# A mixture-of-experts block: the last stage folded into the experts, with the tokens' rows in DRAM

**Trace summary.** One profiled execution on the slowest core, in us unless ns is written; L12 is line 12 of the kernel. 1 busy time (PEld: TensorE's weight loads), 2 busy tenths in 40 slices (PEclk: granted clock), 3 DMA queues, 4 the chain that ended last, 5 costly groups with the idle time before them and its releaser, 6 DMA issues.

```text
span 1206.9 us, 31312 instructions
## 1 busy us (share of the span) xinstructions
PE 1142.8 (95%) x13792; PEld 873.9 (72%) x13792; DVE 556.0 (46%) x1054; ACT 279.3 (23%) x561; POOL 261.9 (22%) x330
## 2 busy tenths in 40 slices
PE   4799999999999999999996999999999999999985
PEld 1699988888888888788875677777777766565642
DVE  1765554343187888866585222222222222222217
ACT  3842111121265666632320000000000000000004
POOL 0000000000220000000003444644545534333220
PEclk9899999999999999999998999999999999999998
DMA  9739854444377777362078999999999999999958
GB/s 376 276 141 320 297 182 134 151 141 148 101 253 236 167 178 158 106 216 74 36 322 314 391 414 414 413 413 412 413 412 411 414 412 414 413 412 410 410 216 323
DMA packets 96155, 345.31 MB, mean 286 GB/s; under 512 B 18563, under 2 KB 47091, under 8 KB 68371
## 3 DMA queue, kind: packets, MB, share of 16 engines
q1 hardware_dynamic: 75107, 312.04, 68.0%
q10 hardware_dynamic: 11696, 14.44, 4.1%
q0 software_dynamic: 9216, 16.82, 3.8%
HBM read 310.18 MB, written 35.14 MB: 286 GB/s over the span
## 4 chain that ended last, share of the span: by engine, by line
PE 37%; DMA 9%; SPq 7%; DVE 3%; issue 1%; POOL 0%; DVEq 0%; POOLq 0%
PE p_layers L2292 19%; PE p_layers L2318 9%; SPq L2071 7%; DMA slot<-in_w_gate_up 5%; DMA ahead<-in_w_gate_up 3%; PE p_y L2094 3%; PE p_y L2096 2%; PE p_y L2095 2%; DVE x L2573 1%; PE p_turn L1823 1%; PE p_turn L1833 1%; DMA arena<-h_rows,arena 1%; DMA raw<-y_rows 0%; DMA y_rows<-arena 0%; DVE x L2561 0%
## 5 line engine op out<-in xcount | busy, mean ns | idle before, releaser
L1917 POOL DMA_INDIRECT arena<-h_rows,arena x96 | 98.9, 1030 | 186.3 <-PE p_layers L2292 159.5
L2213 ACT ACTIVATE arena<-p_layers 128x384 f32<-128x384 f32 x32 | 15.7, 492 | 494.1 <-PE p_layers L2292 494.1
L2241 DVE TENSOR_TENSOR arena<-arena,p_layers 128x384 f32<-128x384 f32 x32 | 17.7, 554 | 240.4 <-ACT arena L2213 240.4
L2292 PE MATMUL p_layers<-slot,xt 128*32 128x256 f32 x2208 | 122.9, 379 | 3.2 <-DMA slot<-in_w_gate_up 3.1
L2161 POOL DMA_INDIRECT y_rows<-arena x96 | 95.7, 997 | 107.1 <-DVE arena L2258 82.8
L2292 PEld LDWEIGHTS p_layers<-slot,xt 128*32 128x32 f32 x2208 | 82.7, 110 | 41.1 <-DMA slot<-in_w_gate_up 4.5
L2094 PE MATMUL p_a<-tokens_high,half_high 128*128 128x512 f32 (+1 forms) x272 | 101.8, 374 | 0.2 <-DVE half_low L707 0.2
L2095 PE MATMUL p_a<-tokens_low,half_high 128*128 128x512 f32 (+1 forms) x272 | 100.9, 371 | 0.0
L2096 PE MATMUL p_a<-tokens_high,half_low 128*128 128x512 f32 (+1 forms) x272 | 100.8, 371 | 0.0
L2292 PE MATMUL p_layers<-raw,xt 128*32 128x256 f32 x1632 | 92.5, 384 | 6.6 <-DVE xt L2226 4.4
L2292 PEld LDWEIGHTS p_layers<-raw,xt 128*32 128x32 f32 x1632 | 63.1, 111 | 34.1 <-DMA raw<-in_w_gate_up 7.8
(11 more groups left out here) (394 smaller groups left out, 2172.7 us busy)
## 6 DMA issues: line engine op xcount, KB each, us to landing
slot<-in_w_gate_up SPq DMA_DIRECT2D x46, 1024.0 KB
raw<-in_w_gate_up SPq DMA_DIRECT2D x34, 1024.0 KB
ahead<-in_w_gate_up SPq DMA_DIRECT2D x32, 1024.0 KB, 22.0
slot<-in_w_down SPq DMA_DIRECT2D x26, 1024.0 KB
raw<-in_w_ada SPq DMA_DIRECT2D x24, 1024.0 KB, 7.8
arena<-in_w_gate_up SPq DMA_DIRECT2D x16, 1024.0 KB
ahead<-in_w_down SPq DMA_DIRECT2D x16, 1024.0 KB, 21.7
raw<-in_w_down SPq DMA_DIRECT2D x14, 1024.0 KB
```

The lines of the kernel that those rows point to most:

```text
L1917: pool.indirect_dma_start(s.xg[n % 2][:, b * SLICE:(b + 1) * SLICE], None, slices, bass.IndirectOffsetOnAxis(ap=s.token[:, b, n:n + 1], ax ...
L2292: last = pe.matmul(first_sums[quad(g), b, :], x.xt[n % 2][:, k, b, :], weights[:, r, 2 * g * ES:2 * (g + 1) * ES], start=(k == 0), stop=(k ...
```

**Starting point.**

- median of 3 runs: 1209.29 us (1208.72 to 1211.7)
- the profiled execution: 1208.8 us, span 1206.9 us
- TensorE busy: 1142.8 us, 95%
- DVE, ACT, GpSimd busy: 556.0, 279.3, 261.9 us (46%, 23%, 22%)
- GpSimd's gathers (L1917) and scatters (L2161): 98.9 and 95.7 us, 96 of each
- expert weights: 192 loads of 1024 KB (some 201 MB)
- HBM: 286 GB/s over the span, 410 to 414 in most slices of the experts

**Computes.**

```python
def hierarchical_moe(h2, w_rg, w_re, w_gate, w_up, w_down):
    lg = (h2 @ w_rg).astype(jnp.float32)
    pg = jax.nn.softmax(lg, axis=-1)
    g_sel = jnp.argmax(lg, axis=-1)
    le = (h2 @ w_re).astype(jnp.float32).reshape(n, N_GROUPS, EXPERTS_PER_GROUP)
    le_sel = jnp.take_along_axis(le, g_sel[:, None, None], axis=1)[:, 0]
    top_w, top_i = lax.top_k(jax.nn.softmax(le_sel, axis=-1), TOP_K)
    top_w = top_w / jnp.sum(top_w, axis=-1, keepdims=True)
    gate = top_w * jnp.take_along_axis(pg, g_sel[:, None], axis=1)
    eid = g_sel[:, None] * EXPERTS_PER_GROUP + top_i
...
    def expert_block(args):
        xb, e = args
        return (jax.nn.silu(xb @ w_gate[e]) * (xb @ w_up[e])) @ w_down[e]
...
        x = x + gt1 * y
        h2 = modulate(rmsnorm(x, g_norm2[i]), sh2, sc2)
        moe = hierarchical_moe(h2.reshape(b * n, d), ...).reshape(b, n, d)
        x = x + gt2 * moe
    return rmsnorm(x, g_final)
```

**Change tried.**

- The stage before the experts no longer modulates rows. It stores each stream row as a record, four quarters of 256 channels with the row's inverse root beside each, to `x_rows`. DVE modulates a record after it was gathered.
- The gate of every place in the lists is made there too, by one more pair of list products on TensorE, after the token lists.
- Experts are taken one from each group in turn, so a token's two experts are at least four steps apart. The first expert's step adds its gated result to the gathered stream row and scatters that to the output. The second gathers that row from the output over its stream row, adds its own result, norms, scales with the final gain and scatters again. A factor from the list (`fin`) chooses between the two; places that are not a second expert's have an index beyond the bound, and nothing is moved for them. The output is filled with the input rows by one DRAM to DRAM copy during the attention.
- The step of DVE and ACT for an expert's result runs two experts behind instead of one; TensorE adds the squares of a row's four quarters by a matmul in the middle of the first layer.
- The last stage is gone. The place of the first four tiles' rows in SBUF becomes a ninth weight slot, loaded while the last tiles are still mixed.

```diff
-SLOTS = 8
-FIRST_SLOT = 5
+SLOTS = 9
+FIRST_SLOT, X_SLOT = 5, 8
...
+                for b in range(2):
+                    sp.wait_ge(h_out[b], 16 * EARLY // 2)
+                sp.wait_ge(routed, EARLY)
+                load_part(sp, a, s.x_slot, s.loaded[X_SLOT], X_SLOT)
...
+def expert(n):
+    return (n % NG) * EPG + n // NG
...
         @block.gpsimd
+            def gather_z(n):
+                e = expert(n)
+                pool.wait_ge(scattered[n % NG], 16 * BLOCKS * (n // NG))
+                for b in range(BLOCKS):
+                    pool.indirect_dma_start(row_of(n, b), None, out_slices, bass.IndirectOffsetOnAxis(ap=s.row[:, b, e:e + 1], axis=0),
+                                            bounds_check=GROUPS * N - 1, oob_is_err=False).then_inc(z_in[n % NG], 16)
+            def gather_x(n):
+                if n >= TURNS_OF_X:
+                    m = n - TURNS_OF_X
+                    pool.wait_ge(scattered[m % NG], 16 * BLOCKS * (m // NG + 1))
+                for b in range(BLOCKS):
+                    gather(pool, a, s, n, b)
...
             for n in range(NE):
+                pool.wait_ge(x_turned, BLOCKS + n)
+                if n >= NG:
+                    gather_z(n)
                 if n + 2 < NE:
-                    pool.wait_ge(x_turned, BLOCKS + n)
-                    gather(pool, a, s, n + 2, 0)
+                    gather_x(n + 2)
...
-                if n >= 1:
-                    scatter(n - 1)
-            scatter(NE - 1)
+                if n >= 2:
+                    scatter(n - 2)
+            scatter(LAST - 1)
+            scatter(LAST)
...
         @block.scalar
+            def whole(n):
+                for b in range(BLOCKS):
+                    squares(n, b)
+                mix_gains(n)
+                roots(n, 0)
...
         @block.vector
+            def modulate(n, b):
+                c.add(stt(s.hx[:, b, :], row_of(n, b), s.xg[n % TURNS_OF_X][:, b, SLICE:SLICE + 1], s.scale2_slices, ALU.mult, ALU.mult))
...
-                    dve.tensor_tensor(x.y[n % 2][:, b * SLICE:(b + 1) * SLICE], sums[:, b, :], x.gate2_slices[:], ALU.mult).then_inc(y_ok, 1)
+                c.step(stt(s.ty[:, b, :], sums[:, b, :], s.gate[:, b, e:e + 1], x.gate2_slices[:], ALU.mult, ALU.mult))
+                tt(row_of(n, b), row_of(n, b), s.ty[:, b, :], ALU.add).then_inc(y_ok, 1)
+            def end_rows(n, k):
+                b0, b1 = rounds(n)[k]
+                e = expert(n)
+                r, w, half, root = (v[:, n % 2, b0:b1] for v in (x.rstd, x.tmp, x.half, x.root))
+                dve.wait_ge(rooted, 2 * (n + k + 1))
+                c.step(dve.reciprocal(r, root))
+                c.step(tt(w, r, r, ALU.mult))
+                c.step(tt(w, w, half, ALU.mult))
+                c.step(stt(r, w, 1.5, r, ALU.add, ALU.mult))
+                c.step(tt(r, r, s.fin[:, b0:b1, e], ALU.mult))
+                c.step(tt(r, r, s.open[:, b0:b1, e], ALU.add))
+                dve.wait_ge(gained, 1 + BLOCKS * (n + 1))
+                for b in range(b0, b1):
+                    stt(row_of(n, b), row_of(n, b), x.rstd[:, n % 2, b:b + 1], gains_of(n)[:, b, :], ALU.mult, ALU.mult).then_inc(scaled, 1)
...
             for n in range(NE):
+                if n >= 2:
+                    for b in range(BLOCKS):
+                        add_y(n - 2, b)
                 if n + 1 < NE:
                     turn_x(n + 1)
+                if n >= 2:
+                    end_rows(n - 2, 0)
                 hidden(n)
-                if n >= 1:
-                    move_y(n - 1)
...
+            for b in range(BLOCKS):
+                add_y(LAST - 1, b)
+            add_y(LAST, 0)
+            end_rows(LAST - 1, 0)
+            add_y(LAST, 1)
+            end_rows(LAST, 0)
+            add_y(LAST, 2)
+            end_rows(LAST, 1)
+            end_rows(LAST, 2)
...
         @block.tensor
+            def add_squares(n, k):
+                b0, b1 = rounds(n)[k]
+                pe.wait_ge(squared, BLOCKS * n + b1)
...
+                pe.matmul(squares_sum(n, k), s.quads, x.ss[:, n % 2, b0:b1], start=True, stop=True).then_inc(summed, 1)
...
                     last.then_inc(used, 1)
+                    if c == 0 and n >= 2:
+                        add_squares(n - 2, 0)
...
-def finish(t, a, s, x, q):
```

More of the change, by code:

```diff
@@ L1430, in _ @@
                 sp.wait_ge(mixed, NT + 1)
[L1431 to L1435, removed]
+                for i in range(FIRST_SLOT, X_SLOT):
+                    load_part(sp, a, s.last_slots[i - FIRST_SLOT], s.loaded[i], i)
+                sp.wait_ge(added, 2 * NT + 1)
                 load_chunk(sp, a, s.raw[1], s.loaded[0], 0, 2)
@@ L1609, in norm_x @@
                     newton(dve, c, rstd[:, 2, one], ss[:, 2, one], tmp[:, 2, one], D, n=1)
[L1610 to L1627, removed]
+                    dve.tensor_copy(s.x_rec[:, n, :, SLICE:REC], rstd[:, 2, one].unsqueeze(2).to_broadcast([P, GROUPS, REC - SLICE])).then_inc(scaled2, 1)
                 def move_x(n):
@@ L1777, in _ @@
                     step(tt(s.gates[:, k, :], den[:], lower[:], ALU.mult))
+                gates = s.gates[:].rearrange("p k i -> p (k i)")
+                step(dve.tensor_copy(pieces[:, 0, :], gates))
+                step(tt(piece_rest[:], gates, pieces[:, 0, :], ALU.subtract))
+                step(dve.tensor_copy(pieces[:, 1, :], piece_rest[:]))
+                step(tt(piece_rest[:], piece_rest[:], pieces[:, 1, :], ALU.subtract))
+                step(dve.tensor_copy(pieces[:, 2, :], piece_rest[:]))
+                for d in range(3):
+                    tt(code[:, :, d, :], one_e.rearrange("p (u e) -> p u e", e=NE), pieces[:, d, :].unsqueeze(2).to_broadcast([P, 2 * NT, NE]),
+                       ALU.mult).then_inc(coded, 1)
+                dve.wait_ge(placed, 5)
+                parts = [p_y[0][:, 1, d * NE:(d + 1) * NE] for d in range(3)]
+                step(dve.tensor_copy(rowf[:], parts[0]))
+                step(tt(rowf[:], rowf[:], parts[1], ALU.add))
+                tt(listed[:, 0, :], rowf[:], parts[2], ALU.add).then_inc(listed_ok, 1)
+                dve.wait_ge(placed, 6)
+                step(dve.tensor_copy(s.gate, p_y[1][:, 1, 0:BLOCKS * NE].rearrange("p (b e) -> p b e", b=BLOCKS)))
             @block.tensor
@@ L1905, in _ @@
                 stay_awake(pe, p_y[0][:, 0, :], s.ident[:], AWAKE_LIST)
+                pe.wait_ge(coded, 7)
+                for u in range(2 * NT):
+                    last = pe.matmul(p_y[0][:, 1, 0:3 * NE], match[:, u, :], code[:, u].rearrange("p d e -> p (d e)"), start=(u == 0), stop=(u == 2 * NT - 1))
+                last.then_inc(placed, 1)
+                pe.wait_ge(listed_ok, 4)
+                for b in range(BLOCKS):
+                    for g in range(GROUPS):
+                        last = pe.matmul(p_y[1][g * QUAD:(g + 1) * QUAD, 1, b * NE:(b + 1) * NE], s.ident[:, b * QUAD:(b + 1) * QUAD], listed[:, 0, :],
+                                         start=(b == 0), stop=(b == BLOCKS - 1))
+                last.then_inc(placed, 1)
 def keep_part(s, name):
@@ L1927, in list_rows @@
     c.step(dve.tensor_scalar(wrap, rowf, -float(N), -float(N), ALU.is_ge, ALU.mult))
-    c.step(dve.scalar_tensor_tensor(token, rowf, 2.0 * N, wrap, ALU.add, ALU.add))
-    c.step(dve.tensor_scalar(row, rowf, 2.0 * N, None, ALU.add))
+    c.step(dve.tensor_scalar(x.over_row[:], rowf, 2.0 * N, None, ALU.add))
+    c.step(dve.scalar_tensor_tensor(rowf, rowf, 2.0 * N, wrap, ALU.add, ALU.add))
+    c.step(dve.tensor_copy(x.over_token[:], rowf))
+    c.step(dve.tensor_copy(x.over_fin[:], digits[:, 2 * n:3 * n]))
+    c.step(dve.scalar_tensor_tensor(rowf, x.over_fin[:], -float(N), rowf, ALU.mult, ALU.add))
+    c.step(dve.tensor_scalar(x.over_z[:], rowf, float(N), None, ALU.add))
 class ExpertTiles:
@@ L1953, in __init__ @@
         self.p_h, self.p_list = self.p_hl[:, 0, :].rearrange("p (k q) -> p k q", k=KE), self.p_hl[:, 1, :]
+        self.p_ss = self.p_hl[:, 0, 0:2 * BLOCKS].rearrange("p (w b) -> p w b", w=2)
         self.over_work = t.sb("over_work", [P, D])
-        self.gate2, self.gate2_slices = t.sb("gate2_rows", [P, D]), t.sb("gate2_slices", [P, SLICE])
+        self.gate2_slices = t.sb("gate2_slices", [P, SLICE])
+        self.eps = t.sb("eps6", [P, 2])
+        self.ss, self.root, self.half, self.rstd, self.tmp = (t.sb(n, [P, 2, BLOCKS]) for n in ("ss6", "root6", "half6", "rstd6", "tmp6"))
 class OverTables:
-    STEPS = 92
+    STEPS = 95
     def __init__(self, s, x):
@@ L2127, in used_by, with rounds, row_of, squares_sum @@
         return place[n, c] + 1
+    def rounds(n):
+        return [(0, BLOCKS)] if n < LAST else [(b, b + 1) for b in range(BLOCKS)]
+    def row_of(n, b):
+        return s.xg[n % TURNS_OF_X][:, b, 0:SLICE]
+    def squares_sum(n, k):
+        return x.p_layers[:, k, 0:1] if n == LAST else x.p_ss[:, n % 2, :]
+    def gains_of(n):
+        return s.hx if n == LAST else s.gains_mixed
     with nc.Block() as block:
```

(142 more changed lines are left out.)

411 lines of the change are left out of this document (167 added, 244 removed).

**Forecast.** TensorE and the DMA engines were both taken to be at their limit in the experts, so every byte moved costs time. 1209 - 20 + 11 - 5 + 1 = 1196, said as 1197 us for small waits, 8 in 10 between 1184 and 1212.

**Outcome.** The edit cost 0.97% of the run time.

The changed kernel takes 1221.55 us (median of 4 runs, 1216.92 to 1223.52), the kernel before 1209.65 us: a ratio of 1.0097, with a 95% interval of 1.0076 to 1.0117. It is slower by about 12 us, where 1197 us was forecast.

A forecast was written before the change was run, and what follows sets the result against it.

The forecast's parts named there:

- The second gather's bytes: Expert stage: second experts gather their token's row from the output, half a set of gathers more in the DMA stream, +11 us.
- The ninth slot: Weight ring: a ninth slot brings 2.1 MB of loads forward into the idle stretch at 600 us, -5 us.
- The end: After the last expert: 30 us of last stage removed, 10 us of longer chain before the last scatter added, net -20.
- The lists: Before the first expert: longer gate lists, less the last tile's modulation that goes away, about +1 us.
- The strongest rival: Experts: GpSimd's nine indirect transfers pace each at 17.3 us instead of 16.1, about 1228 us; chance of slower overall 0.15.

**Why the prediction was wrong.**

The forecast was 1197 us, from a sum of four terms: the last stage gone, less a longer chain behind the last expert (-20), the second gather's bytes (+11), the ninth slot (-5), longer lists (+1). The kernel took 1221.55 us. **The main cause of the slowdown is a transfer that was in none of the four: the copy of the input rows into the output, 4.2 MB from DRAM to DRAM, issued in the middle of the attention.** With this copy moved to the mixing stage and nothing else altered, the kernel took 1212.13 us, 9.4 us less; with this copy alone put into the kernel before, that took 6.6 us more (1216.54 us). The copy is not the whole of the miss: with it moved, the kernel is still 2.2 us slower than the kernel before, where the forecast had it 12 us faster. Of that rest, the larger parts are the rate at which the experts' DMA ran (some 7 us, cause open) and the end (5.4 us).

- **The step that failed: the copy had no term in the sum.** The sum covers the experts, their lists, the early slot and the end; of the attention it says nothing, and so the copy counted as free. But SyncE loads the attention's bias tables and its rows while it runs, and before, DVE waits for no bias table. With 4.2 MB more on the DMA engines from 425 us on, SyncE took 18.2 us instead of 2.6 to issue four loads, the bias tables behind them were issued 15.7 us later, and a load of query and key rows landed after 23.2 us instead of 7.7. Packets of 2 KB instead of 64 KB helped little (1219.85 us), so the size of the packets is not what matters most here. The same copy in the mixing stage, where the DMA share had been 0.00 to 0.14, delays nothing. One part stays open: 7.8 of the 11.6 us are a second wait, which ended at 493.4 us, long after the copy had landed (442.6); the next load of query and key rows took 17.5 us there instead of 6.9. With the copy alone in the kernel before that load took 10.6 us and there was no second wait.

- **The second gather's bytes: right.** Forecast +11 us; with the copy moved and these bytes taken away as well, every instruction left in place, the kernel took 1201.12 us, 11.0 less than with them (1212.13).

- **The ninth slot: right.** Forecast -5 us; with the copy moved and eight slots the kernel took 1216.66 us, 4.5 us more than with nine.

- **The end: -14.6 us instead of -20.** The sum took away the 30 us between the last scatter's landing and the program's end, and added 10 us for the new chain behind the last matmul. The chain was sized well: the last scatter starts 11.4 us after the start of the last matmul, where it was 1.6 us before. From the trace after, the chain that ended last (start, us, what), from the last expert's second block on; of the last scatter, which starts at 1210.1, it has the end only:

```profile
1200.96 0.41 DVE arena L2410
...
1204.33 0.41 DVE arena L2410
...
1207.24 0.50 DVE x L2427
...
1208.52 0.83 POOL out L2255
...
1210.48 0.57 POOL out L2255
```

The last two blocks go one behind another, 3.4 us each: add, square, root, six small steps, scale. What the sum left out comes behind the last scatter: it put the program's end at that scatter's landing, but the end came at 1221.7 us, and the DMA engines are quiet from 1213 us on:

```profile
1211.00:1213.00 2.00, 0.00 (x0) 0.00 (x0) 0.00 (x0) 0.00 (x0) 0.06 (x1) 0.50 0.03 6
1213.00:1216.00 3.00, 0.00 (x0) 0.00 (x0) 0.00 (x0) 0.00 (x0) 0.00 (x0) 0.50 0.00 0
1216.00:1222.00 6.00, 0.00 (x0) 0.00 (x0) 0.00 (x0) 0.00 (x0) 0.00 (x0) 0.50 0.00 0
```

  The last packet ends at 1211.9 us, and GpSimd's wait for its scatters is over at 1212.3, 2.2 us after the last one started (5.9 us before, when the DMA engines were busy). Then comes a DRAIN on GpSimd, at the end of the block of engine programs: 8.9 us long here, and 6.9 us in the kernel before (count, duration in ns, start; before, then after):

```profile
L2129 POOLq DRAIN  x1: 6939/6939/6939, 1177.4 to 1177.4; - x1
L2216 POOLq DRAIN  x1: 8902/8902/8902, 1212.6 to 1212.6; - x1
```

  In the kernel before it ran from 1177.4 to 1184.4 us, and the last stage, to 1206.9 us, hid it. In the changed kernel nothing runs beside it, and with the copy moved it is 8.9 us again. So 9.4 us follow the landing where the sum had none, and the landing is 3.7 us shorter; why the DRAIN takes so long, no run shows.

- **The lists: +2.8 us instead of +1.** The first rows have landed at 663.3 us, but DVE is still making the gates' lists and comes to the rows at 665.9; then it modulates them (0.5 and 0.4 us) before it transposes, which the kernel before did ahead of the gather. There DVE began to transpose as soon as the rows had landed, at 652.5 us. The last tile's modulation, which goes away, gives back less than this takes.

- **The weights' rate: -1.5%, not foreseen.** The experts took 15.1 us more between their first and last matmul. The gather's bytes (+11.0) and the slot (-4.5) make 6.5 of that. Of the rest, 7.3 us follow from the rate: 174 loads of 1.05 MB and 21.1 MB of gathers and scatters are 203.5 MB, 501 us at 406 GB/s and 494 us at 412. By the trace's packet records an 8 KB weight packet took 321.5 ns on average between 720 and 940 us, and 317.9 before, 1.1% more. Why is open. It is not the experts' order (413 GB/s with that alone in the kernel before), not the second gather's bytes (404 to 407 GB/s without them), not the ninth slot (406 to 407 with eight, but for the last stretch), and the packets took as long while DVE was busy (320.8 ns) as while it was not (322.5). What is left to suspect was not tried by itself: the records of 257 words in place of rows of 256, the scatters to the output in place of `y_rows`, and the new places in SBUF. The records' packets of 4112 bytes took 173 ns where 4096 bytes took 165. The Trainium skill, in "DMA: Bandwidth & Descriptors", section "How a descriptor splits into AXI transactions", says that the first transaction of a descriptor that does not start at a multiple of 256 bytes begins at the boundary below, and that the bytes it fetches without use still cost beats of the transfer. The trace does not settle whether that is the reason for the longer packets; they are too few to make 7 us, and no run here shows them to hold up the weights.

- **The strongest rival named a time close to the measured one (1228 us), but by a mechanism that is not there.** It had GpSimd's nine issues an expert at 1.69 us each set the pace. Issued one behind another they take 1.30 us, as in two gathers of the trace after (start, duration, and the idle time before):

```profile
803.49 1.00 POOL L1954 DMA_INDIRECT x<-x_rows,arena  x1 [0.30 <-issue]
804.79 1.00 POOL L1954 DMA_INDIRECT x<-x_rows,arena  x1 [0.30 <-issue]
```

  The gap of 0.71 us that the rival was built on was read where every scatter had to wait for DVE's result of its block. Nine issues are 11.7 of an expert's 16.0 us, TensorE has no gap between 700 and 1000 us, and with the copy moved, all nine issues left in and only the bytes of the second gather gone the kernel took 1201.12 us.

By the medians: the copy's place +9.4, the gather's bytes +11.0, the ninth slot -4.5, and all else together -4.0 make the +11.9 us. That rest agrees with the single traces: the end's -14.6, the lists' +2.8, and some +8 in the experts, most of it the lower rate.

**What to carry to other kernels.**

Price every transfer that a change adds, also one that looks free because nothing waits for its result for hundreds of microseconds: ask which loads run on the same engines at that moment, and how much slack these have. A stretch where the loads' consumer waits for nothing may still be one where the loads come just in time; a copy that can be put anywhere belongs where the DMA share is near zero. And when a stage is removed from the end, size the new end to the program's last event, not to the last landing: what the stage hid now stands alone.

**What the runs showed of the hardware that was not expected.**

- A DRAM to DRAM copy of a whole array went out as 64 packets of 64 KB, of 2.9 us each by the trace's packet records, and took 17.6 us for 4.2 MB. In packets of 2 KB it still cost nearly as much (1219.85 us instead of 1221.55; DVE waited 7.4 us instead of 11.6).
- While that copy was under way on ACT's queue, single issues on SyncE took up to 8.8 us instead of 0.6, so that loads were late that had not even been issued.
- GpSimd's indirect transfers follow one another every 1.30 to 1.35 us (some 1.0 busy and 0.30 of gap) as long as nothing makes them wait, also when they were issued with a bound of 0.
- A DRAIN on GpSimd at the end of the program took 8.9 us in the changed kernel, with the scatters landed and no transfer under way, and 6.9 us in the kernel before, where a later stage hid it.
